# Weights in memory block by block, and the modulation as fused multiply-adds on VectorE at the heads of the first feed-forward's rounds

## The chip, the core and the metric

The kernel runs on one core of a Trainium2 chip. Its engines are TensorE (PE, with the weight loads PEld), VectorE (DVE), ScalarE (ACT), GpSimd (POOL) and SyncE (SP), which issues most loads. The metric is the device time of one execution in microseconds. All weights come from memory in each execution. The arrays that the kernel receives are prepared on the host before the time starts.

## What is computed

Two transformer blocks follow each other, on a sequence of 1024 rows of width 1024. The first mixes dilated attention and a long convolution, and ends with a feed-forward; the second mixes a gated delta rule and a pooling, and has a feed-forward of its own. The second block is modulated: a vector c, and a second one for a context, give six vectors of 1024 that scale and shift its norms.

```
def modulation(cond, w_mod, b_mod):
    m = jax.nn.silu(cond) @ w_mod + b_mod
    return jnp.split(m[..., None, :], N_MOD, axis=-1)
...
    sh1, sc1, gt1, sh2, sc2, gt2 = modulation(c, w_mod, b_mod)
    csh1, csc1, cgt1, csh2, csc2, cgt2 = modulation(c_ctx, w_mod, b_mod)
...
    merged = jax.nn.sigmoid(z_ga) * y_attn + jax.nn.sigmoid(z_gc) * y_conv
    x = x + rms_norm(merged @ w_mix_out[l], g_post_mix[l])
    h = rms_norm(x, g_pre_ffn[l])
    x = x + rms_norm(swiglu_ffn(h, w_ffn_in[l], w_ffn_out[l]), g_post_ffn[l])
```

w_mod is 1024 x 6144, 24 MB, and is multiplied by two columns only. Of the context's six vectors the first two are used. All this is float32.

## The kernel before

A list of steps is written first (the class Plan), and each engine then executes its part of each step in the order of the list. Between engines semaphores tell what is done. So the order in which the plan adds steps is the order of each engine's queue, and an instruction that waits holds all that stand behind it on its engine.

**Weights.** They come in blocks of 512 KB as tiles of 128 x 1024 (`fetch`). A column block is 8 x 128 rows by 128 columns, a row block 2 x 128 rows by 512 columns. SP loads a block into one of three tiles `raw` (L1508). ACT rounds it to `whi` (L1863) and DVE subtracts that from it for `wlo` (L2085); the pair lies in one of five slots. A product in float32 precision is then three products in a faster format, hi by hi, lo by hi, hi by lo. DVE's split gives the `raw` slot free again. `prefetch` adds fetches up to four blocks ahead of the block in use, but not into a slot whose release is not planned yet.

**The modulation.** Its 48 blocks (`w_mod_2`) are column blocks that are not split: PE reads `raw` itself as the stationary side of eight products with the two columns of `context`, two passes each (L1664), and DVE adds the bias (L2118). The `raw` slot is held until PE has used it. `modulate` is called at the end of each of the 16 rounds of `first_mix_outputs` (two halves of eight) and of each of the first 32 of the 44 rounds of the first `feed_forward` (two halves of 22), as long as blocks are left.

**A round of the mixing**: conv_out (eight terms) and attn_out (four terms) on PE, four operations on DVE that gate and add them (`mix`, last of them `m_lo`, L2239), and in between a piece of what runs beside, in half 0 the merging of the second half's attention heads (`merge`, o in L2208, turned on PE in L1675). After each half come the product with w_mix_out, and the residual. **A round of the feed-forward**: gate and up on PE with 24 matmuls each, silu on ACT, the product t on DVE (L2289), `a_hi` on ACT (L1982), `a_lo` on DVE (L2291), then the modulation. The splits of the next round's gate and up stand in front of t in DVE's queue, or behind, as the prefetch found slots. After 22 rounds comes the product with w_ffn_out ("down", L1745), the residual and the norm of the next half.

```
                self.weights_done(gate, gate_full)
                self.prefetch()
                st = self.add("ffn_mul", "ffn", act=1, dve=2, y=two.y, full=two.full, silu=st.act_done, f=f[:, :],
                ...
                self.prefetch()
                self.modulate()
```

Of the kernel before, what the change touches and what calls it, by code (L numbers as in the profile page):

```python
# [13 lines left out]
P = 128  # L14
# [24 lines left out]
DH = 4  # L39
# [111 lines left out]
class Plan:  # L151
# [263 lines left out]
    def setup(self, rows, tap_rows):  # L415
# [34 lines left out]
        self.mods, self.mod_ready = 0, []  # L450
# [35 lines left out]

    def modulated_gain(self, col, gain, index, n):
        st = self.add("mod_gain", "mod", dve=n, ready=self.mod_ready, gain=gain,
# [293 lines left out]
    def first_mix_outputs(self, free):  # L782
# [9 lines left out]
        assert self.cursor == end  # L792
        self.add("row_load", src=broadcast(a["g_post_mix"], D), dst=gain[:, :], free=latest(free), sem="in_gain")
# [112 lines left out]
    def feed_forward(self, free, source, target, gain, shift, gain_ready, post_ready, conv_gate, names, spare=(), then=None):  # L906
# [26 lines left out]
        for half in range(2):  # L933
            a_ready = []
            for j in range(KF):
                gate = self.weights_take(names[0])
# [40 lines left out]
                self.modulate()  # L977
# [680 lines left out]
def tensor_program(pe, plan, sems):  # L1658
# [19 lines left out]
    for st in plan.steps:  # L1678
# [14 lines left out]
        elif kind in ("glu_gate", "glu_up", "gate", "v", "qk", "conv_out_mm", "attn_out_mm", "ffn_gate", "ffn_up", "ffn_side",  # L1693
                      "z", "qkv", "pool", "pool_mix", "conv_mean", "mod"):
# [4 lines left out]
            product(st.y, st.terms).then_inc(sems[st.full[0]], 1)  # L1699
        elif kind == "toep":  # L1700
# [375 lines left out]
def vector_program(dve, plan, sems):  # L2076
    w = Once(dve, sems)
    for st in plan.steps:
# [37 lines left out]
        elif kind == "mod":  # L2116
            w.wait_ge(*st.full)
            dve.tensor_tensor(st.dst, st.y, st.shift, ALU.add).then_inc(sems["mod_dve"], 1)  # L2118
        elif kind == "mod_gain":
            for token in st.ready:  # L2120
                w.wait_ge(*token)
            for col, scale in st.pairs:
                dve.scalar_tensor_tensor(col, scale, 1.0, st.gain, ALU.add, ALU.mult).then_inc(sems["mod_dve"], 1)
# [425 lines left out]

def gates_behind(g, pair):  # L2550
# [4 lines left out]
def column_blocks(w, name, cols, k=KD, width=P):  # L2555

    return [(name, w.rearrange("(k p) n -> p k n", p=P)[:, :, c:c + width], k, width, True) for c in cols]


def row_blocks(w, name, c0, k_all):  # L2560

    return [(name, w.rearrange("(k p) n -> p k n", p=P)[:, k:k + 2, c0:c0 + HALF], 2, HALF, True)
            for k in range(0, k_all, 2)]


def first_plan(a):

    w, plan = a["w_in"][0], []
# [120 lines left out]
```

## Time and profile before

| | us |
|---|---|
| median of three runs | 4504.81 |
| lowest and highest | 4497.71, 4510.28 |
| the profiled execution | 4504.68 |
| its span | 4502.9 |
| PE busy in it | 3906.7 (87%) |
| DVE busy | 2039.4 (45%) |
| ACT busy | 1238.5 (28%) |
| first mixing's outputs, about | 1224 to 1566 |
| first feed-forward, about | 1566 to 2390 |

The profile shows one execution of the program. A span begins with the first and ends with the last instruction; the profiled execution's own time is 1.8 us more. Busy shares say how much an engine works, not which one holds up the rest; for that there are the chain of waits, followed back from the last instruction, and the start times of a repeated instruction from round to round. In rows of the timeline the square bracket tells how long the engine was idle before the row, and what ended that.

### The profile page before, as it was taken

The page shows a single profiled execution, that of the slowest core. Times are in us where ns is not written, and L with a number is a line of the kernel's source. Part 1 is how long each engine was busy: PE and PEld are TensorE (multiplying, and loading weights), DVE is VectorE, ACT ScalarE, POOL GpSimd, SP SyncE. Part 2 cuts the span into 40 slices and gives each one's busy share as a digit, 9 for nine tenths or more (in the row PEclk, how much of TensorE's full clock was granted, in tenths as well). Part 3 has the DMA queues.
Part 4 walks back from the last instruction along what each step waited for, and adds up shares of the span by engine and source line. Part 5 has one row for each costly group of instructions (what it writes and reads, how often), then busy time and mean ns, then how long its engine had stood idle before and what let it go on. Part 6 is the DMA issues. An engine that isn't in the chain of part 4 may idle for free.

```text
span 4502.9 us, 47572 instructions
## 1 busy us (share of the span) xinstructions
PE 3906.7 (87%) x19519; PEld 3232.7 (72%) x19519; DVE 2039.4 (45%) x3405; ACT 1238.5 (28%) x1911; POOL 349.2 (8%) x404
## 2 busy tenths in 40 slices
PE   7699998998498899999995996688987679999997
PEld 5577876877277788878784775578886468877875
DVE  5555254255454432433334544444455444444542
ACT  3133233233323322322223221212211222233321
POOL 1000000000000000000000000333332000000000
PEclk9889989899799999999997996799999789999998
DMA  4411112121254444434333212100001332234332
GB/s 109 81 56 55 48 51 62 44 59 46 90 181 138 157 126 123 139 116 130 97 103 112 75 64 79 59 20 20 20 10 41 111 107 80 85 108 122 102 94 70
DMA packets 419259, 381.45 MB, mean 85 GB/s; under 512 B 15854, under 2 KB 344291, under 8 KB 419044
## 3 DMA queue, kind: packets, MB, share of 16 engines
q1 hardware_dynamic: 395732, 301.65, 22.3%
q0 software_dynamic: 23312, 76.77, 5.7%
q8 instruction: 155, 2.54, 0.2%
q14 instruction: 60, 0.49, 0.0%
HBM read 323.63 MB, written 54.72 MB: 84 GB/s over the span
## 4 chain that ended last, share of the span: by engine, by line
PE 53%; DVE 10%; DMA 5%; ACT 3%; issue 2%; POOL 2%; POOLq 0%; SPq 0%; DVEq 0%; ACTq 0%
PE bank L1664 31%; PE bank L1745 13%; PE bank L1669 8%; DMA x<-scratch_x 2%; POOL C L1650 1%; DVE x L2257 1%; PE bank L1675 1%; DVE acc L2319 1%; DVE wlo L2085 1%; DMA x<-in_x_dram 1%; DVE bank L2254 1%; ACT whi L1863 1%; DVE T L2432 1%; DMA conv<-scratch_conv 0%; DVE A L2412 0%
## 5 line engine op out<-in xcount | busy, mean ns | idle before, releaser
L2085 DVE TENSOR_TENSOR wlo<-raw,whi 128x1024 fp32r<-128x1024 f32 (+1 forms) x421 | 504.1, 1202 | 1026.0 <-ACT whi L1863 1025.0
L1664 PE MATMUL bank<-half_hi,whi 128*128 128x512 f32 x1664 | 666.4, 401 | 30.9 <-DVE wlo L2085 16.7
L1664 PE MATMUL bank<-half_hi,wlo 128*128 128x512 f32 x1664 | 662.2, 398 | 0.0
L1664 PE MATMUL bank<-half_lo,whi 128*128 128x512 f32 x1664 | 661.3, 397 | 0.0
L1863 ACT ACTIVATE whi<-raw 128x1024 fp32r<-128x1024 f32 (+1 forms) x421 | 433.4, 1035 | 597.9 <-PE bank L1745 290.7
L1664 PE MATMUL bank<-h_hi,whi 128*128 128x512 f32 x1024 | 416.4, 407 | 3.0 <-DVE h_lo L2211 1.6
L1664 PE MATMUL bank<-h_hi,wlo 128*128 128x512 f32 x1024 | 410.0, 400 | 0.0
L1664 PE MATMUL bank<-h_lo,whi 128*128 128x512 f32 x1024 | 408.6, 399 | 0.0
L1664 PEld LDWEIGHTS bank<-half_hi,whi 128*128 128x128 f32 x1664 | 316.7, 190 | 105.4 <-DVE wlo L2085 18.1
L1664 PEld LDWEIGHTS bank<-half_lo,whi 128*128 128x128 f32 x1664 | 316.6, 190 | 73.8 <-issue 0.5
L1664 PEld LDWEIGHTS bank<-half_hi,wlo 128*128 128x128 f32 x1664 | 315.7, 190 | 71.9
L2152 DVE SCALAR_TENSOR_TENSOR conv<-u,vec,conv 128x1024 f32<-128x1024 f32 x240 | 307.9, 1283 | 6.3
L1745 PE MATMUL bank<-whi,a_hi 128*128 128x512 f32 x704 | 282.2, 401 | 12.5 <-issue 12.5
L1745 PE MATMUL bank<-whi,a_lo 128*128 128x512 f32 x704 | 279.5, 397 | 0.0
L1745 PE MATMUL bank<-wlo,a_hi 128*128 128x512 f32 x704 | 279.4, 397 | 0.0
L1664 PEld LDWEIGHTS bank<-h_hi,whi 128*128 128x128 f32 x1024 | 198.5, 194 | 47.8 <-issue 3.4
L1664 PEld LDWEIGHTS bank<-h_hi,wlo 128*128 128x128 f32 x1024 | 197.1, 193 | 44.4
L1664 PEld LDWEIGHTS bank<-h_lo,whi 128*128 128x128 f32 x1024 | 197.9, 193 | 42.0
L1745 PEld LDWEIGHTS bank<-whi,a_hi 128*128 128x128 f32 x704 | 133.1, 189 | 44.1 <-issue 13.4
L1664 PE MATMUL bank<-v,turned 128*128 128x65 f32 x560 | 102.7, 336 | 64.9 <-ACT turned L1920 64.4
L1745 PEld LDWEIGHTS bank<-wlo,a_hi 128*128 128x128 f32 x704 | 133.1, 189 | 32.3
L1745 PEld LDWEIGHTS bank<-whi,a_lo 128*128 128x128 f32 x704 | 133.2, 189 | 30.9
(359 smaller groups left out, 5863.1 us busy)
## 6 DMA issues: line engine op xcount, KB each, us to landing
raw<-in_w_in_dram SPq DMA_DIRECT2D x92, 512.0 KB, 3.9
raw<-in_w_ffn_in_dram SPq DMA_DIRECT2D x88, 512.0 KB, 5.4
raw<-in_w_up_dram SPq DMA_DIRECT2D x88, 512.0 KB, 3.8
raw<-in_w_mod_dram SPq DMA_DIRECT2D x48, 512.0 KB, 3.9
raw<-in_w_ffn_out_dram SPq DMA_DIRECT2D x44, 512.0 KB, 3.8
raw<-in_w_down_dram SPq DMA_DIRECT2D x44, 512.0 KB, 3.4
scratch_x<-x POOLq DMA_DIRECT2D x24, 512.0 KB, 3.0
x<-scratch_x SPq DMA_DIRECT2D x24, 512.0 KB, 3.8
```

Of the source, the lines that this page charges most:

```text
L1650: pool.tensor_tensor(st.m["C"][:, :, :], st.m["L"][:, :, :], st.level, ALU.mult).then_inc(sems[f"{st.sem}_pool"], 1)
L1664: done = pe.matmul(out, lhsT, rhs, start=n == 0, stop=n == len(terms) - 1)
L1669: done = pe.matmul(bank[:, h * P:(h + 1) * P], lhsT, rhs, start=True, stop=True)
L1675: done = pe.transpose(bank[:width, n * P:n * P + rows], piece, ident[:rows, :rows])
L1745: done = pe.matmul(st.banks[t][:, :], a, b, start=st.first and n == 0, stop=st.last and n == len(terms) - 1)
L1863: act.activation(st.hi, st.raw, ACT.Copy).then_inc(sems["weight_act"], 1)
L2085: dve.tensor_tensor(st.lo, st.raw, st.hi.bitcast(F32), ALU.subtract).then_inc(sems["weight_dve"], 1)
L2152: dve.scalar_tensor_tensor(st.acc, src, weight, st.acc, ALU.mult, ALU.add).then_inc(done, 1)
L2254: dve.scalar_tensor_tensor(bank[:, :], bank[:, :], inv, st.gain[:, cols], ALU.mult, ALU.mult).then_inc(done, 1)
L2257: dve.tensor_tensor(st.x[:, cols], st.x[:, cols], bank[:, :], ALU.add).then_inc(done, 1)
L2319: dve.scalar_tensor_tensor(st.acc, src, weight, st.acc, ALU.mult, ALU.add).then_inc(done, 1)
L2432: dve.tensor_tensor(x, x, st.banks[n][:, :], ALU.subtract).then_inc(done, 1)
```

## The change

It has two parts.

*Layout.* Eleven weight matrices are rearranged on the host (`laid_out`) so that each block is one stretch of 512 KB in memory, 4 KB for each partition. Before, a column block was read in pieces of 512 bytes, a row block in pieces of 2 KB.

*Modulation.* A block of w_mod_2 is now a row block: 2 x 128 rows by 512 columns. DVE multiplies each of its two 128 x 512 pieces by the context's value of the partition and adds it to an accumulator `mod_acc`, one operation for each piece; in the first four of the twelve column chunks, which both vectors need, there are two accumulators and four operations. Four blocks make a chunk of 512 columns. Then PE sums the accumulators over the partitions with the column of 1/1024 that was there already (4 or 8 products), and DVE multiplies by 1024 and adds the bias (`modulation_sums`). Four blocks (chunk 4) stand at the ends of the odd rounds of half 1 of the mixing, none in half 0, and the other 44 at the heads of the 44 rounds of the first feed-forward; in the list of blocks each stands ahead of its round's gate and up. The chunks with four operations are those of rounds 0 to 15.

The core of the diff:

```diff
     def modulate(self):
         if self.taken == len(self.blocks) or self.blocks[self.taken][0] != "mod":
             return
-        j = self.mods
+        c, kp = divmod(self.mods, KD // 2)
+        c = MOD_ORDER[c]
         self.mods += 1
         block = self.weights_take("mod")
-        b, st = self.project("mod", "mod", 2, [(block.hi[:, k, :], self.context[:, k, :]) for k in range(KD)],
-                             [block.ready, self.context_ready], dve=1, dst=self.mod[:, j, :],
-                             shift=self.v_b_mod[:, j:j + 1].to_broadcast([P, 2]))
-        self.weights_done(block, st.full)
-        self.release(b, st.dve_done)
-        self.mod_ready = [st.dve_done]
+        pair = (0, 1) if c < 2 * KD // 4 else (0,)
+        acc = [self.acc[m][(self.mods - 1) // 4 % len(self.acc[m])] for m in pair]
+        st = self.add("mod", "mod", dve=2 * len(pair), ready=latest(block.ready, self.context_ready), first=kp == 0,
+                      acc=[x[:, :] for x in acc], before=None if kp == 0 else self.mod_last,
+                      free=latest(*[self.acc_free[x.name] for x in acc]) if kp == 0 else [],
+                      terms=[[(m, block.hi[:, k, :], self.context[:, 2 * kp + k, m:m + 1]) for m in pair] for k in range(2)])
+        self.mod_last = st.dve_done
+        self.weights_done(block, self.mod_last)
+        if kp == KD // 2 - 1:
+            self.mod_full.append((c, pair, acc, self.mod_last))
...
+    def modulation_sums(self):
+        while self.mod_full:
+            c, pair, acc, acc_done = self.mod_full.pop(0)
+            b, bank_free = self.take()
+            y = self.bank[b][:, 0:8].rearrange("p (j m) -> p j m", m=2)
+            st = self.add("mod_sum", "modsum", dve=1, bank_free=bank_free, full=self.full(b), acc_done=acc_done,
+                          sums=[(y[:, j, m:m + 1], acc[m][:, j * P:(j + 1) * P], self.mean[:, 0:1]) for j in range(4) for m in pair],
+                          mean_ready=self.mean_ready, dst=self.mod[:, 4 * c:4 * c + 4, 0:len(pair)], y=y[:, :, 0:len(pair)],
+                          shift=self.v_b_mod[:, 4 * c:4 * c + 4].unsqueeze(2).to_broadcast([P, 4, len(pair)]))
+            self.release(b, st.dve_done)
+            for x in acc:
+                self.acc_free[x.name] = [st.full]
+            self.mod_ready = [st.dve_done]
...
             for j in range(KF):
+                self.modulation_sums()
+                self.modulate()
                 gate = self.weights_take(names[0])
...
                 self.prefetch()
-                self.modulate()
...
+        elif kind == "mod_sum":
+            w.wait_ge(*st.acc_done)
+            for token in latest(st.bank_free, st.mean_ready):
+                w.wait_ge(*token)
+            for y, acc, column in st.sums:
+                done = product(y, [(acc, column)])
+            done.then_inc(sems[st.full[0]], 1)
...
         elif kind == "mod":
-            w.wait_ge(*st.full)
-            dve.tensor_tensor(st.dst, st.y, st.shift, ALU.add).then_inc(sems["mod_dve"], 1)
+            done, n = sems["mod_dve"], st.dve
+            for token in latest(st.ready, st.free):
+                w.wait_ge(*token)
+            if st.before:
+                w.wait_ge(*st.before)
+            for k, terms in enumerate(st.terms):
+                if k:
+                    w.wait_ge("mod_dve", n + len(terms))
+                for m, weight, column in terms:
+                    if st.first and k == 0:
+                        dve.tensor_scalar(st.acc[m], weight, column, None, ALU.mult).then_inc(done, 1)
+                    else:
+                        dve.scalar_tensor_tensor(st.acc[m], weight, column, st.acc[m], ALU.mult, ALU.add).then_inc(done, 1)
+        elif kind == "mod_sum":
+            w.wait_ge(*st.full)
+            dve.scalar_tensor_tensor(st.dst, st.y, float(D), st.shift, ALU.mult, ALU.add).then_inc(sems["modsum_dve"], 1)
...
+MOD_ORDER = (4, 0, 1, 2, 3, 5, 6, 7, 8, 9, 10, 11)
...
 def column_blocks(w, name, cols, k=KD, width=P):
 
-    return [(name, w.rearrange("(k p) n -> p k n", p=P)[:, :, c:c + width], k, width, True) for c in cols]
+    return [(name, w[c // P].rearrange("p (k n) -> p k n", k=k), k, width, True) for c in cols]
 
 
 def row_blocks(w, name, c0, k_all):
 
-    return [(name, w.rearrange("(k p) n -> p k n", p=P)[:, k:k + 2, c0:c0 + HALF], 2, HALF, True)
-            for k in range(0, k_all, 2)]
+    return [(name, w[k // 2, c0 // HALF].rearrange("p (k n) -> p k n", k=2), 2, HALF, True) for k in range(0, k_all, 2)]
...
+def by_columns(w):
+
+    k, n = w.shape
+    return w.reshape(k // P, P, n // P, P).transpose(2, 1, 0, 3).reshape(n // P, P, k)
+
+
+def by_rows(w):
+
+    k, n = w.shape
+    return w.reshape(k // (2 * P), 2, P, n // HALF, HALF).transpose(0, 3, 2, 1, 4).reshape(k // (2 * P), n // HALF, P, 2 * HALF)
...
-    mod = a["w_mod_2"][0].rearrange("(k p) n -> p k n", p=P)
-    mods = [("mod", mod[:, :, j * P:(j + 1) * P], KD, P, False) for j in range(6 * KD)]
-    for _ in range(2):
+    plan += column_blocks(a["t_glu"], name, [(GA0, GC0)[slot] - GLU0 + j * P])
+    mods = [("mod", a["t_mod"][k // 2, c].rearrange("p (k n) -> p k n", k=2), 2, HALF, False) for c in MOD_ORDER for k in range(0, KD, 2)]
+    for half in range(2):
         for j in range(KD):
-            plan += column_blocks(a["w_conv_out"][0], "conv_out", [j * P])
-            plan += column_blocks(a["w_attn_out"][0], "attn_out", [j * P], k=4)
-            plan.append(mods.pop(0))
+            plan += column_blocks(a["t_conv_out"], "conv_out", [j * P])
+            plan += column_blocks(a["t_attn_out"], "attn_out", [j * P], k=4)
+            if half == 1 and j % 2:
+                plan.append(mods.pop(0))
...
-            plan += column_blocks(w_in, names[0], [j * P]) + column_blocks(w_in, names[1], [FFN + j * P])
             if between:
                 plan.append(between.pop(0))
+            plan += column_blocks(w_in, names[0], [j * P]) + column_blocks(w_in, names[1], [FFN + j * P])
```

The feed-forward on DVE, rounds 0 to 1 of half 0. Before, from the residual's last operation (L2257; t and a_lo are L2289 and L2291, the modulation L2118):

```order
L2257 TENSOR_TENSOR x1_1_119<-x1_1_119,bank5 128x512 [waits s_resid_dve]
L2085 TENSOR_TENSOR wlo4_0_61<-raw1_0_50,whi4_0_60 128x1024 [waits s_weight_act]
L2289 TENSOR_TENSOR t0_2_143<-g0_2_141,bank2 128x512 [waits s_phase_act,s_phase_dve,s_phase_pe,s_phase_pool,s_bank2,s_ffn_act]
L2291 TENSOR_TENSOR a0_lo_2_146<-t0_2_143,a0_hi_2_145 128x512 [waits s_ffn_act]
L2118 TENSOR_TENSOR mod_0_65<-bank6,vec_0_64 128x2 [waits s_bank6]
L2085 TENSOR_TENSOR wlo0_0_53<-raw0_0_49,whi0_0_52 128x1024 [waits s_weight_act]
L2085 TENSOR_TENSOR wlo1_0_55<-raw1_0_50,whi1_0_54 128x1024 [waits s_weight_act]
L2289 TENSOR_TENSOR t1_2_144<-g1_2_142,bank1 128x512 [waits s_bank1,s_ffn_act]
L2291 TENSOR_TENSOR a1_lo_2_148<-t1_2_144,a1_hi_2_147 128x512 [waits s_ffn_act]
L2118 TENSOR_TENSOR mod_0_65<-bank3,vec_0_64 128x2 [waits s_bank3]
```

After (the splits are L2115, t and a_lo L2333 and L2335, the fused operations L2157 and L2159, the sum's last step L2162):

```order
L2301 TENSOR_TENSOR x1_1_119<-x1_1_119,bank4 128x512 [waits s_resid_dve]
L2162 SCALAR_TENSOR_TENSOR mod_0_65<-bank6,vec_0_64 128x4 [waits s_bank6]
L2157 TENSOR_SCALAR mod_acc1_1_127<-raw0_0_49,context_0_66 128x512 [waits s_raw0]
L2157 TENSOR_SCALAR mod_acc2_1_128<-raw0_0_49,context_0_66 128x512
L2159 SCALAR_TENSOR_TENSOR mod_acc1_1_127<-raw0_0_49,context_0_66,mod_acc1_1_127 128x512 [waits s_mod_dve]
L2159 SCALAR_TENSOR_TENSOR mod_acc2_1_128<-raw0_0_49,context_0_66,mod_acc2_1_128 128x512
L2115 TENSOR_TENSOR wlo3_0_59<-raw1_0_50,whi3_0_58 128x1024 [waits s_weight_act]
L2115 TENSOR_TENSOR wlo4_0_61<-raw2_0_51,whi4_0_60 128x1024 [waits s_weight_act]
L2333 TENSOR_TENSOR t0_2_146<-g0_2_144,bank0 128x512 [waits s_phase_act,s_phase_dve,s_phase_pe,s_phase_pool,s_bank0,s_ffn_act]
L2335 TENSOR_TENSOR a0_lo_2_149<-t0_2_146,a0_hi_2_148 128x512 [waits s_ffn_act]
L2159 SCALAR_TENSOR_TENSOR mod_acc1_1_127<-raw0_0_49,context_0_66,mod_acc1_1_127 128x512 [waits s_mod_dve,s_raw0]
L2159 SCALAR_TENSOR_TENSOR mod_acc2_1_128<-raw0_0_49,context_0_66,mod_acc2_1_128 128x512
```

Before, one short addition stands behind a_lo; now four long operations stand there, and the splits of the next gate and up behind them.

The same rounds on SP, the loads of weights. Before:

```order
L1508 DMA raw2_0_51<-in_w_mod_2_dram 128x8x128 [waits s_weight_dve]
L1508 DMA raw0_0_49<-in_w_ffn_in_dram 128x8x128 [waits s_weight_dve]
L1508 DMA raw1_0_50<-in_w_ffn_in_dram 128x8x128 [waits s_weight_dve]
L1508 DMA raw2_0_51<-in_w_mod_2_dram 128x8x128 [waits s_bank6]
L1508 DMA raw0_0_49<-in_w_ffn_in_dram 128x8x128 [waits s_weight_dve]
L1508 DMA raw1_0_50<-in_w_ffn_in_dram 128x8x128 [waits s_weight_dve]
L1508 DMA raw2_0_51<-in_w_mod_2_dram 128x8x128 [waits s_bank3]
```

After:

```order
L1531 DMA raw1_0_50<-in_t_ffn_in_dram 128x1024 [waits s_weight_dve]
L1531 DMA raw2_0_51<-in_t_ffn_in_dram 128x1024 [waits s_weight_dve]
L1531 DMA raw0_0_49<-in_t_mod_dram 128x1024 [waits s_mod_dve]
L1531 DMA raw1_0_50<-in_t_ffn_in_dram 128x1024 [waits s_weight_dve]
L1531 DMA raw2_0_51<-in_t_ffn_in_dram 128x1024 [waits s_weight_dve]
L1531 DMA raw0_0_49<-in_t_mod_dram 128x1024 [waits s_mod_dve]
L1531 DMA raw1_0_50<-in_t_ffn_in_dram 128x1024 [waits s_weight_dve]
L1531 DMA raw2_0_51<-in_t_ffn_in_dram 128x1024 [waits s_weight_dve]
```

The load of a modulation block waited for a product on PE (a bank's semaphore); it now waits for the modulation before it on DVE (s_mod_dve), and gate and up of the next round stand behind it.

The mixing, half 1, on SP. Before, from round 2 on (`sg` are the gates):

```order
L1508 DMA raw0_0_49<-in_w_mod_2_dram 128x8x128 [waits s_bank1]
L1508 DMA raw1_0_50<-in_w_conv_out_dram 128x8x128 [waits s_weight_dve]
L1508 DMA raw2_0_51<-in_w_attn_out_dram 128x4x128 [waits s_weight_dve]
L1534 DMA sg0_1_139<-scratch_gates 128x512 [waits s_mix_dve]
L1534 DMA sg0_1_139<-scratch_gates 128x512
L1508 DMA raw0_0_49<-in_w_mod_2_dram 128x8x128 [waits s_bank4]
L1508 DMA raw1_0_50<-in_w_conv_out_dram 128x8x128 [waits s_weight_dve]
```

After:

```order
L1531 DMA raw0_0_49<-in_t_conv_out_dram 128x1024 [waits s_mod_dve]
L1531 DMA raw1_0_50<-in_t_attn_out_dram 128x512 [waits s_weight_dve]
L1531 DMA raw2_0_51<-in_t_mod_dram 128x1024 [waits s_weight_dve]
L1531 DMA raw0_0_49<-in_t_conv_out_dram 128x1024 [waits s_weight_dve]
L1557 DMA sg1_1_143<-scratch_gates 128x512 [waits s_mix_dve]
L1557 DMA sg1_1_143<-scratch_gates 128x512
L1531 DMA raw1_0_50<-in_t_attn_out_dram 128x512 [waits s_weight_dve]
L1557 DMA sg0_1_142<-scratch_gates 128x512 [waits s_mix_dve]
L1557 DMA sg0_1_142<-scratch_gates 128x512
L1531 DMA raw2_0_51<-in_t_conv_out_dram 128x1024 [waits s_mod_dve]
```

Here a load of conv_out for every second round (the first and the last row) now waits for a modulation on DVE, where before each modulation's load waited for PE.

## Rows read from the trace of the kernel before

**Rows 1.** The page's busy line of PE: us, share of span, instructions.

```profile
PE 3906.7 (87%) x19519; PEld 3232.7 (72%) x19519; DVE 2039.4 (45%) x3405; ACT 1238.5 (28%) x1911; POOL 349.2 (8%) x404
```

**Rows 2.** Chain of waits, first feed-forward: start, us, what ran.

```profile
1566.22 268.23 PE bank L1664 x1320
...
1986.96 246.57 PE bank L1664 x1128
...
2235.80 12.97 PE bank L1745 x48
```

**Rows 3.** Groups by line and form: busy us, mean ns, idle before.

```profile
L1664 PE MATMUL bank<-context,raw 128*128 128x2 f32 x768 | 88.3, 246 | 0.0
...
L2282 DVE SCALAR_TENSOR_TENSOR t<-g,ffn_taps,t 128x512 f32<-128x512 f32 x88 | 66.2, 752 | 3.1
...
L2279 DVE TENSOR_SCALAR t<-g,ffn_taps 128x512 f32<-128x512 f32 x44 | 21.4, 487 | 40.1 <-ACT g L1969 38.6
```

**Rows 4.** Timeline of DVE, feed-forward rounds without a modulation: start us, us, instruction.

```profile
2122.16 0.69 DVE L2289 TENSOR_TENSOR t<-g,bank 128x512 f32<-128x512 f32 x1 [2.83 <-PE bank L1664]
...
2133.31 0.69 DVE L2289 TENSOR_TENSOR t<-g,bank 128x512 f32<-128x512 f32 x1 [2.83 <-PE bank L1664]
```

**Rows 5.** Timeline of SP, feed-forward rounds with a modulation.

```profile
1601.80 0.37 SPq L1508 DMA_DIRECT2D raw<-in_w_mod_dram  x1
...
1614.73 0.37 SPq L1508 DMA_DIRECT2D raw<-in_w_mod_dram  x1
```

**Rows 6.** Timeline of DVE in the second feed-forward (x2: two in a row).

```profile
3809.12 1.54 DVE L2282 SCALAR_TENSOR_TENSOR t<-g,ffn_taps,t 128x512 f32<-128x512 f32 x2
3812.30 1.23 DVE L2085 TENSOR_TENSOR wlo<-raw,whi 128x1024 fp32r<-128x1024 f32 x1 [1.65 <-ACT whi L1863]
3813.44 0.68 DVE L2289 TENSOR_TENSOR t<-g,bank 128x512 f32<-128x512 f32 x1
```

**Rows 7.** Timeline of ACT, the round of rows 5.

```profile
1609.26 1.07 ACT L1863 ACTIVATE whi<-raw 128x1024 fp32r<-128x1024 f32 x1 [0.57 <-DMA raw<-in_w_ffn_in_dram]
```

**Rows 8.** Timeline of DVE, the same round.

```profile
1610.36 1.23 DVE L2085 TENSOR_TENSOR wlo<-raw,whi 128x1024 fp32r<-128x1024 f32 x1 [0.42 <-ACT whi L1863]
1613.11 0.69 DVE L2289 TENSOR_TENSOR t<-g,bank 128x512 f32<-128x512 f32 x1 [1.53 <-PE bank L1664]
1614.50 0.69 DVE L2291 TENSOR_TENSOR a_lo<-t,a_hi 128x512 fp32r<-128x512 f32 x1 [0.70 <-ACT a_hi L1982]
1615.11 0.15 DVE L2118 TENSOR_TENSOR mod<-bank,vec 128x2 f32<-128x2 f32 x1
```

**Rows 9.** Busy us by window: PE, PEld, DVE, ACT, POOL, clock, DMA share, GB/s.

```profile
1579.00:1582.00 3.00, 3.00 (x15) 2.44 (x14) 0.00 (x0) 0.43 (x1) 0.00 (x0) 1.00 1.17 304
5.00:10.00 5.00, 0.00 (x0) 0.00 (x0) 0.00 (x0) 0.00 (x0) 5.00 (x10) 1.00 1.01 393
...
1271.00:1283.00 12.00, 10.85 (x59) 8.92 (x58) 10.21 (x17) 3.21 (x5) 0.00 (x0) 1.00 0.54 152
```

**Rows 10.** DMA issues by tile: count, KB, median us to landing.

```profile
raw<-in_w_up_dram SPq DMA_DIRECT2D x88, 512.0 KB, 3.8
...
raw<-in_w_down_dram SPq DMA_DIRECT2D x44, 512.0 KB, 3.4
```

**Rows 11.** Timeline of DVE, mixing half 0, rounds 2 and 3.

```profile
1264.97 0.69 DVE L2239 TENSOR_TENSOR m_lo<-sg,m_hi 128x512 fp32r<-128x512 f32 x1 [0.70 <-ACT m_hi L1954]
...
1276.87 0.69 DVE L2239 TENSOR_TENSOR m_lo<-sg,m_hi 128x512 fp32r<-128x512 f32 x1 [0.70 <-ACT m_hi L1954]
```

**Rows 12.** Timeline of SP behind mixing half 0.

```profile
1299.96 11.05 SPq L1508 DMA_DIRECT2D raw<-in_w_mix_out_dram  x5
1312.11 0.37 SPq L1529 DMA_DIRECT2D conv<-scratch_conv  x1
```

**Rows 13.** Timeline of SP, mixing half 1.

```profile
1463.05 0.38 SPq L1508 DMA_DIRECT2D raw<-in_w_mod_dram  x1
...
1473.14 0.38 SPq L1508 DMA_DIRECT2D raw<-in_w_mod_dram  x1
```

More of the change, by code:

```diff
@@ L792, in first_mix_outputs @@
         assert self.cursor == end
+        self.acc = [[self.place(f"mod_acc{i}", [P, HALF]) for i in range(2)], [self.place("mod_acc2", [P, HALF])]]
+        self.acc_free = {x.name: latest(free) for group in self.acc for x in group}
+        self.after_mod = self.cursor
         self.add("row_load", src=broadcast(a["g_post_mix"], D), dst=gain[:, :], free=latest(free), sem="in_gain")
@@ L2574, in first_plan @@
         base = g * NH * HD
-        plan += row_blocks(w, "v", 2 * ATTN_W + base, KD)
+        plan += row_blocks(a["t_v"], "v", base, KD)
         for pair in range(NH // 2):
-            plan += column_blocks(w, "q", [base + pair * P]) + column_blocks(w, "k", [ATTN_W + base + pair * P])
+            plan += column_blocks(a["t_qk"], "q", [base + pair * P]) + column_blocks(a["t_qk"], "k", [ATTN_W + base + pair * P])
             if pair % 2:
@@ L2580, in first_plan @@
             for name, slot, j in gates_behind(g, pair):
-                plan += column_blocks(w, name, [(GA0, GC0)[slot] + j * P])
+                plan += column_blocks(a["t_glu"], name, [(GA0, GC0)[slot] - GLU0 + j * P])
     name, slot, j = GATES[-1]
-    plan += column_blocks(w, name, [(GA0, GC0)[slot] + j * P])
-    mod = a["w_mod_2"][0].rearrange("(k p) n -> p k n", p=P)
-    mods = [("mod", mod[:, :, j * P:(j + 1) * P], KD, P, False) for j in range(6 * KD)]
-    for _ in range(2):
+    plan += column_blocks(a["t_glu"], name, [(GA0, GC0)[slot] - GLU0 + j * P])
@@ L2591, in first_plan @@
         for c in range(2):
-            plan += row_blocks(a["w_mix_out"][0], "mix_out", c * HALF, KD)
-    return plan + ffn_plan(a["w_ffn_in"][0], a["w_ffn_out"][0], ("ffn_gate", "ffn_up", "ffn_down"), mods)
+            plan += row_blocks(a["t_mix_out"], "mix_out", c * HALF, KD)
+    return plan + ffn_plan(a["t_ffn_in"], a["t_ffn_out"], ("ffn_gate", "ffn_up", "ffn_down"), mods)
 def second_plan(a):
-    w = a["w_in_2"][0]
-    plan = row_blocks(w, "z", 3 * DW, KD)
+    plan = row_blocks(a["t_z"], "z", 0, KD)
@@ L2606, in second_plan @@
     for _ in range(2):
         for c in range(2):
-            plan += row_blocks(a["w_out_2"][0], "w_out", c * HALF, KD)
-    return plan + ffn_plan(a["w_up_2"][0], a["w_down_2"][0], ("up_gate", "up", "down"))
+            plan += row_blocks(a["t_out"], "w_out", c * HALF, KD)
+    return plan + ffn_plan(a["t_up"], a["t_down"], ("up_gate", "up", "down"))
 def ffn_plan(w_in, w_out, names, between=()):
@@ L2634, in schedule @@
     x1 = p.first_mix_outputs(free)
-    free = p.begin_phase(p.after_half)
+    free = p.begin_phase(p.after_mod)
     p.add("row_load", src=broadcast(a["g_post_ffn"], D), dst=p.post[:, :], free=latest(free), sem="in_post")
@@ L2676 @@
     arrays, arg = {}, {}
-    for name, value in {**inputs, **constants()}.items():
+    tiled = ("w_in", "w_conv_out", "w_attn_out", "w_mix_out", "w_ffn_in", "w_ffn_out", "w_mod_2", "w_in_2", "w_out_2", "w_up_2",
+             "w_down_2")
+    kept = {name: value for name, value in inputs.items() if name not in tiled}
+    for name, value in {**kept, **laid_out(inputs), **constants()}.items():
         value = np.ascontiguousarray(value)
```

32 lines of the change are left out of this document (22 added, 10 removed).

## The prediction

> **What bounds the kernel now.** I read the page first: TensorE (PE) is busy 87% of the span, VectorE (DVE) less than half [rows 1]. Then the chain of waits over the stages that hold a modulation: the two halves of the first feed-forward are two unbroken PE pieces of 268 and 247 us, broken by the residual and the norm [rows 2]. So in these stages PE sets the pace, and the modulation is on it. Groups by line and form give 768 PE instructions for 48 modulations, 16 each [rows 3]. What one costs there is best read from the round times: DVE's gate-times-up product comes every 11.15 us in the rounds without a modulation [rows 4], and SP issues the modulation's load every 12.93 us in the rounds with one [rows 5]. The difference, **1.78 us of PE per modulation**, is what the change takes away.
>
> **The change part by part.** *PE.* 48 x 1.78 = 85.4 us go, and 48 additions of 0.15 us on DVE with them [rows 8]. Added are 64 products with a two-pass fp32 column that sum over partitions. By the row of the removed ones, 88.3 us over 768, an instruction is 0.115 us of PE, so 64 x 2 x 0.11 = 14 us come back, mostly at the heads of rounds. If PE still set the pace everywhere, the time would fall by 71 us.
>
> *The loop that the change closes in the feed-forward.* The raw ring has three slots and a round takes three blocks, so the load of the modulation of round j+1 waits for the slot that the modulation of round j holds. Before, PE released that slot at the end of its round, and gate and up of the next round were queued behind on SP; all of it was back long before PE needed it. Now DVE releases it, after two or four fused operations at the head of the round; SP then issues modulation, gate and up in that order; ScalarE (ACT) and DVE split gate and up; and on DVE the product t and a_lo of round j stand behind those splits, and the next modulation behind a_lo. That is a ring DVE, SP, DMA, ACT, DVE, with a period of its own:
> - two dependent fused operations on 128x512, 1.54 us [rows 6] (one alone 0.75 [rows 3]);
> - from the issue of the modulation's load to ACT's split of the third block: 1609.26 - 1601.80 = 7.46 us before [rows 5, 7];
> - from there to DVE's split 1.10 [rows 7, 8]; from the split to the next DVE operation 1.14 [rows 6]; from t to a_lo 1.39, from a_lo to the next operation 0.61 [rows 8].
>
> Without the loads this is 5.8 us with the release. With 7.46 us of loads the period would be 13.25 us, more than PE's 11.15. So what the first part of the change, the layout, does to the loads decides.
>
> *The layout.* A column block now comes in pieces of 4 KB per partition where it came in 512 B pieces, a row block in 4 KB for 2 KB. A stretch of the 512 B loads moved 304 GB/s with the DMA engines full (share 1.17); the x loads at the start, 4 KB rows, 393 GB/s at share 1.01 [rows 9]. Three blocks are 1.573 MB: 5.2 us at the one rate, 4.0 us at the other, and with the ramp the saving is 1.2 to 1.5 us. The landing times agree in direction: the single loads of w_up in 512 B pieces take 3.8 us, those of w_down in 2 KB pieces 3.4 us [rows 10], that is 0.4 us per block, 1.2 for three. I take 1.45, towards the upper end, since 4 KB is past w_down's 2 KB: 6.0 us from issue to the third split. The Trainium skill ("DMA: Bandwidth & Descriptors", Specifications) puts the least transfer for line rate at 512 B, by which the old pieces would already be full speed and the layout would give nothing. The rows speak against that: the same full engines moved 29% more in 4 KB pieces. What the rule would give is the second rival.
>
> So the period is 5.8 + 6.0 = **11.8 us with two operations**. With four, two accumulators alternate; four operations lie between 2.7 (0.67 each, no waiting) and 3.08 us (twice the dependent pair), I take 2.9: **13.15 us**. Both are over PE's 11.15, so PE falls from the bound to 0.65 or 2 us idle in each round; the 71 us become slack, and the sums over partitions lie in that slack too.
>
> *Sum for half 0* (16 rounds of four operations, 6 of two). PE's piece starts at 1566.22, one split of 1.25 us behind the residual, so DVE is free for the first modulation at 1564.95. From there 16 x 13.15 + 6 x 11.8 = 281.2; ten operations open a chunk as a plain multiply, 0.49 for 0.75 us [rows 3], -2.6; the last round's way to PE, by the same pieces, about +0.7. The down product then starts at 1844.2, against 1834.45 and some 0.6 of issue: **+9 us**. *Half 1* (22 of two): 1986.96 - 1.25 + 22 x 11.8 - 1.3 + 0.7 = 2244.7 against 2235.8 [rows 2]: **+9 us**. Before, round 0 and half of round 1 had run beside the residual; now the first modulation stands behind the residual on DVE and its loop starts there.
>
> *First mixing, half 0.* Its eight modulations go from PE. Rounds 1 to 3 do not profit: there m_lo comes every 11.9 us by DVE's merging of heads (12 us windows with PE idle for 1.15 [rows 9, 11]). Rounds 4 to 7 do, 3 x 1.78 = 5.3, and the conv_out block is fetched without the modulation's load ahead of it, about 2.5 more. What follows is the load of the conv rows, which SP issues at 1312.11 behind five mix_out loads [rows 12]; it moves up with m_lo: **-8 us**. Bounds: 0 if those loads, not m_lo, hold it, -12.5 if all seven rounds profit.
>
> *First mixing, half 1.* Before, 10.09 us per round on PE [rows 13]. Without modulations a pair of rounds would take PE 16.6. But the load of the second round's conv_out takes the slot of a modulation that stands at the end of the odd round on DVE: a loop like the one above over two rounds, about 19.3 us for 20.2. The first round that counts starts when DVE has finished the residual in both kernels. Some 3 us are won in three pairs, and the x loads that follow give part back: **0**, bounds -10 and +4.
>
> *Elsewhere.* The layout shortens each weight load by 0.4 to 0.5 us. In the other stages PE is the bound and weights are prefetched, so only the first block of a stage shows: a few of them, **-3**, bounds 0 and -15. The profiled run is 4504.68 us against a span of 4502.9, so 1.8 us lie around it and it stands on the median of 4504.81. Sum: 4504.7 + 9 + 9 - 8 + 0 - 3 = **4511 us**, with +-0.3 us per round of the loop, the load's uncertainty, worth 13 us either way.
>
> **The rivals.** (1) *PE stays the bound:* loads so much faster, or fused operations so much shorter, that the loop is under 11.15. It needs 0.65 us less in 28 rounds and 2 us less in 16. For it: the busy DMA engines here are shared by three loads only. Against it: the fixed part, 5.8 us, is measured piece by piece. Full size: 4504.7 - 71 = 4434; with only the two-operation rounds freed (28 x 0.65 = 18) 4493. (2) *The layout gives nothing, slower:* loads stay at 7.46 us, period 13.25 and 14.6, 44 x 1.45 = 64 more: 4575. For it: packets per partition may not be the limit of a load; against it the rows on the two rates. It decides from 0.4 us per round, where the sum passes +13.5 us. (3) *The layout pays elsewhere:* first blocks and the x loads between halves share the DMA engines with weights; 20 to 30 us less in all, 4485.
>
> **How the numbers follow.** A measurement of this kernel tells about 0.3%, 13.5 us, from no change. The forecast has 0.58: within it 0.05 faster, 0.36 same, 0.17 slower, since its centre lies 6 us above the median. Rival 1 in full 0.12 and in part 0.06 (on the edge of same, most of it faster), rival 2 0.14, rival 3 0.10. Faster 0.27, same 0.39, slower 0.34. The range leaves out the full rival 1 and the far end of rival 2: 4455 to 4570.
>
> **What would show it.** In the changed kernel: DVE's product t every 11.8 us in late rounds and 13.15 in the first sixteen; SP's modulation load issued right behind DVE's last fused operation; the idle time of ACT ended by the ffn_in loads; PE idle before each gate, released by DVE's wlo; three loads from issue to third split in 6.0 us; in mixing half 0 no PE row with the context. If t comes every 11.15 to 11.3, rival 1 holds; if 13.2 and more in late rounds, rival 2. The forecast would also be wrong if PE's short waits cost it the granted clock: a window with 1.15 us idle in 12 kept 1.00 [rows 9], so I give that no term, but 2 us in 13 is beyond it.

## The result, and the profile after

The changed kernel takes 4537.06 us (median of four runs, 4536.26 to 4545.71) where the kernel before takes 4507.55. The ratio is 1.0073, 95% interval 1.0059 to 1.0087: **slower by 0.7%**, 30 us. The forecast was 4511, with no difference the likeliest (0.39) and slower next (0.34); the sign is that of its centre, the size is not.

The profiled execution of the changed kernel took 4545.71 us, its span is 4543.9, so this trace is some 9 us above the median and 41 above the trace before. Where the two traces stand apart, at events that both have:

| event | before | after | difference |
|---|---|---|---|
| load of the conv rows, first half | 1145.00 | 1140.92 | -4 |
| the same, second half [rows 12] | 1312.11 | 1303.28 | -9 |
| last x load of the residual ahead of the feed-forward | 1557.53 | 1549.88 | -8 |
| first down product of half 0 | 1835.04 | 1850.87 | **+16** |
| last x load of the residual of half 0 | 1978.53 | 1996.18 | +18 |
| first down product of half 1 [rows 2] | 2235.80 | 2275.93 | **+40** |
| end of the span | 4502.9 | 4543.9 | +41 |

So the two stretches of gate and up lose 23 us each, and hardly anything else does. Of each 23, 8 lie ahead of PE's first matmul (in half 0 it starts 16.9 us behind the start of the last x load, before 8.7) and 15 in the rounds and their end. In the page's chain of waits, the engines' shares of the span before and after:

```profile
PE 53%; DVE 10%; DMA 5%; ACT 3%; issue 2%; POOL 2%; POOLq 0%; SPq 0%; DVEq 0%; ACTq 0%
PE 41%; DVE 13%; DMA 10%; ACT 4%; issue 3%; POOL 2%; SPq 1%; POOLq 0%; DVEq 0%; ACTq 0%
```

The chain itself, in order of time (start us, us, what): where before one PE piece of 268 us stood [rows 2], each round now has its load of weights on the chain, with ACT's and DVE's pieces too short to be listed in between.

```profile
1614.95 5.80 DMA raw<-in_t_ffn_in_dram
1628.25 4.64 DMA raw<-in_t_ffn_in_dram
1641.63 4.85 DMA raw<-in_t_ffn_in_dram
...
2128.61 5.37 DMA raw<-in_t_ffn_in_dram
2140.63 5.51 DMA raw<-in_t_ffn_in_dram
```

PE's waits from 1540 to 2330 us (engine, line, what ended it: us in total, times, longest) are 86.8 us in all; before, they were 17.5. Of the 72.6, 43.5 are the openings of the two halves (21.7 and 21.8; before 7.8 and 6.5) and 29 the rounds; the 14.2 stand ahead of the two down products.

```profile
PE bank L1687 <- DVE wlo L2115: 72.6, 29, 21.8
PE bank L1775 <- issue: 14.2, 2, 7.5
```

One turn of the ring with two fused operations, from half 1, first on DVE (timeline: start us, us, instruction; the row of 2138.22 is the modulation, those of 2145.58 and 2147.26 the splits of the next gate and up, 2148.40 and 2149.78 t and a_lo):

```profile
2138.22 1.53 DVE L2159 SCALAR_TENSOR_TENSOR mod_acc<-raw,context,mod_acc 128x512 f32<-128x512 f32 x2
2145.58 1.23 DVE L2115 TENSOR_TENSOR wlo<-raw,whi 128x1024 fp32r<-128x1024 f32 x1 [5.83 <-ACT whi L1893]
2147.26 1.22 DVE L2115 TENSOR_TENSOR wlo<-raw,whi 128x1024 fp32r<-128x1024 f32 x1 [0.45 <-ACT whi L1893]
2148.40 0.68 DVE L2333 TENSOR_TENSOR t<-g,bank 128x512 f32<-128x512 f32 x1
2149.78 0.69 DVE L2335 TENSOR_TENSOR a_lo<-t,a_hi 128x512 fp32r<-128x512 f32 x1 [0.70 <-ACT a_hi L2012]
```

The loads of the same turn, from SP's timeline:

```profile
2139.78 0.33 SPq L1531 DMA_DIRECT2D raw<-in_t_mod_dram  x1
2140.15 0.91 SPq L1531 DMA_DIRECT2D raw<-in_t_ffn_in_dram  x2
```

The second of the two splits on ACT, of up:

```profile
2146.16 1.06 ACT L1893 ACTIVATE whi<-raw 128x1024 fp32r<-128x1024 f32 x1 [0.62 <-DMA raw<-in_t_ffn_in_dram]
```

SP issues the modulation's load 0.03 us after the fused operations end. From there 6.38 us to ACT's split of the third block, 1.10 to DVE's, 1.14 to t, 1.38 to a_lo, and 0.61 to the next modulation: 12.2 us a round, and t, which waited for PE in every round before [rows 4, 8], has no wait of its own left. So PE, and its clock, is not on this ring. In the rounds with four operations t comes at 1623.01 and 1636.38: 13.4 us.

### The profile page after: what moved, and what is told of

It is laid out like the page before. It is cut to its first block, busy times and chain, and to the rows that moved or that the text cites. A ratio compares the mean times of both kernels' runs of the same rounds, so it can differ in the third digit from the quotient of the medians.

```text
span 4543.9 us, 46380 instructions
## 1 busy us (share of the span) xinstructions
PE 3869.9 (85%) x18879; PEld 3179.2 (70%) x18879; DVE 2120.2 (47%) x3497; ACT 1239.5 (27%) x1911; POOL 349.2 (8%) x404
## 4 chain that ended last, share of the span: by engine, by line
PE 41%; DVE 13%; DMA 10%; ACT 4%; issue 3%; POOL 2%; SPq 1%; POOLq 0%; DVEq 0%; ACTq 0%
PE bank L1687 19%; PE bank L1775 13%; PE bank L1692 8%; DMA raw<-in_t_ffn_in_dram 5%; DMA x<-scratch_x 2%; DVE mod_acc L2159 2%; ACT whi L1893 2%; POOL C L1673 1%; DVE wlo L2115 1%; DVE x L2301 1%; PE bank L1698 1%; DVE acc L2363 1%; DMA raw<-in_t_conv_out_dram 1%; DMA x<-in_x_dram 1%; DVE t L2333 1%
## 5 line engine op out<-in xcount | busy, mean ns | idle before, releaser
L2115 DVE TENSOR_TENSOR wlo<-raw,whi 128x1024 fp32r<-128x1024 f32 (+1 forms) x421 | 504.1, 1202 | 1037.7 <-ACT whi L1893 1036.1
```

The lines of the kernel that those rows point to most:

```text
L2115: dve.tensor_tensor(st.lo, st.raw, st.hi.bitcast(F32), ALU.subtract).then_inc(sems["weight_dve"], 1)
```

## The experiments

The theory: the loss is the ring that the held `raw` slot and SP's order close over DVE, and everything on it counts in full. The rivals: DVE's added work as such, PE's clock in the waits, or the new layout.

**The layout alone** (e1): the modulation stays on PE as before, its blocks as column blocks. The lines show where its list of blocks differs from the changed kernel's.

```diff
-            if half == 1 and j % 2:
-                plan.append(mods.pop(0))
+            plan.append(mods.pop(0))
...
-        "t_ffn_out": by_rows(inputs["w_ffn_out"][0]), "t_mod": by_rows(inputs["w_mod_2"][0]),
+        "t_ffn_out": by_rows(inputs["w_ffn_out"][0]), "t_mod": by_columns(inputs["w_mod_2"][0]),
```

> The new layout alone, with the modulation on PE as before. Theory (the loss comes from the ring that the modulation on DVE closes through the raw slot, and the layout only shortens loads): PE stays the bound in the feed-forward, rounds stay at 12.93 us; 4490 to 4505 us, 0 to 15 under before. From SP's issue of the modulation to ACT's split of the third block 6.3 us, before 7.46. Rival (the contiguous blocks themselves disturb other stages): over 4515 us.

4491.58 us against 4505.22 in the same batch, ratio 0.9975 (0.9966 to 0.9984): 14 us faster, as the theory had it. Rounds with a modulation still take 12.93 us, PE's. From issue to the third split it is 6.60 and 6.50 us (1641.48 to 1648.08, 1654.41 to 1660.91). In these two traces most of what is won lies ahead of the mixing's outputs: the first load of the conv rows is issued at 1132.91, before at 1145.00.

**The modulation on DVE, in the old layout** (e2): the same plan, the blocks read from the arrays as they were.

> The modulation on DVE as in the changed kernel, with the weights in their old layout, so that column blocks come in 512 B pieces and row blocks in 2 KB pieces. Theory (the ring sets the period, loads are a term of it): issue to third split 7.2 us for 6.35, so 0.9 us more in each of 44 rounds, periods 13.0 and 14.2; 40 us over the changed kernel and some more from other stages, 4580 to 4590 us. Rival (the ring is not the bound; DVE's own work and the ends of the halves make the loss): within 10 us of the changed kernel, 4527 to 4547 us.

4603.4 us, ratio 1.0221 (1.0206 to 1.0236). The layout is worth 14 us to the kernel whose rounds PE sets, and 66 us to the one with the ring (4603.4 against 4537.1). DVE's timeline shows it: t is 13.49 us apart in the two rows below and 13.3 on average in the rounds of half 1 (12.9 to 14.0), against 12.2. The loss was more than expected: from issue to third split is mostly 7.4 to 7.5 us (1644.20 to 1651.58), not 7.2, so the 44 rounds hold some 47 us, and e1's 14 for the rest of the kernel come on top.

```profile
2129.29 0.68 DVE L2333 TENSOR_TENSOR t<-g,bank 128x512 f32<-128x512 f32 x1
...
2142.78 0.68 DVE L2333 TENSOR_TENSOR t<-g,bank 128x512 f32<-128x512 f32 x1
```

**Two operations for four** (e4):

```diff
+        used, pair = pair, (0,)
         st = self.add("mod", "mod", dve=2 * len(pair), ...
-            self.mod_full.append((c, pair, acc, self.mod_last))
+            self.mod_full.append((c, used, [acc[0]] * len(used), self.mod_last))
```

> The changed kernel with two fused operations for four in the rounds 0 to 15: the context's column of the modulation is left out, and c's result stands in its place. Theory (the ring): 1.35 us less in 16 rounds, 21 us less, 4513 to 4519 us, and t every 12.1 us there as in the late rounds. Rival (DVE has slack there, the loss is elsewhere): 4535 to 4540 us.

4520.07 us, 17 less than the changed kernel where 21 were expected, 1 us above the range given. In its trace t comes every 12.1 us in these rounds, for 13.4. And yet DVE is busy for less than half of them in the changed kernel (18.83 of 40 us from 1600 to 1640): an engine with that much idle time decides, because its operations stand on the ring.

**The modulation between the splits and t** (e3): one line moved, and the order of the blocks in the list.

```diff
-                self.modulate()
                 gate = self.weights_take(names[0])
...
                 self.prefetch()
+                self.modulate()
                 st = self.add("ffn_mul", ...
...
-            if between:
-                plan.append(between.pop(0))
             plan += column_blocks(w_in, names[0], ...
+            if between:
+                plan.append(between.pop(0))
```

> One thing moved: each modulation of the feed-forward stands between the splits of a later round's gate and up and the product t, and its block behind gate and up in the list. DVE does the same work. Theory (the ring): t, a_hi and a_lo, 2 us, leave the ring, and its period falls to 1.5 + 6.35 + 1.1 + 1.15 = 10.1 us with two operations, under PE's 11.15, and to 11.5 with four; t of the last round is no longer behind four splits of w_ffn_out. 16 x 1.8 + 28 x 0.95 = 55 us and up to 14 us at the ends less than the changed kernel: 4465 to 4485 us, t every 11.15 to 11.3 us in the late rounds. Rival (DVE's added work, or the clock that PE loses by waiting): 4525 to 4540 us.

4463.36 us, ratio 0.9911 (0.9897 to 0.9926): 74 us less than the changed kernel with the same work on every engine, and 42 less than before. In DVE's timeline t has its wait for PE back, every 11.15 us, and the splits and the modulation stand in that time:

```profile
2130.21 0.69 DVE L2333 TENSOR_TENSOR t<-g,bank 128x512 f32<-128x512 f32 x1 [5.00 <-PE bank L1687]
2131.60 0.70 DVE L2335 TENSOR_TENSOR a_lo<-t,a_hi 128x512 fp32r<-128x512 f32 x1 [0.70 <-ACT a_hi L2012]
2132.55 2.36 DVE L2115 TENSOR_TENSOR wlo<-raw,whi 128x1024 fp32r<-128x1024 f32 x2 [0.25 <-ACT whi L1893]
2134.82 1.53 DVE L2159 SCALAR_TENSOR_TENSOR mod_acc<-raw,context,mod_acc 128x512 f32<-128x512 f32 x2
2141.36 0.69 DVE L2333 TENSOR_TENSOR t<-g,bank 128x512 f32<-128x512 f32 x1 [5.00 <-PE bank L1687]
```

This rules out DVE's added work as the cause, and the new layout with it. It does not test PE's clock apart, since PE's waits go too; against the clock stands that t does not wait for PE in the changed kernel's rounds. The terms gave 69 us at most, so it is a little more than they hold.

**SP's order** (e8): the held slot stays, only the issuing engine of the modulation's load changes (with semaphores of its own for these loads).

```diff
-        if kind == "fetch":
+        if kind == "fetch" and st.split:
             ...
             sp.dma_start(st.view, st.src).then_inc(sems[st.sem], 16)
...
+        elif kind == "fetch" and not st.split:
+            for token in st.raw_free:
+                w.wait_ge(*token)
+            pool.dma_start(st.view, st.src).then_inc(sems[st.sem], 16)
```

> The changed kernel with the 48 loads of modulation blocks issued by POOL in place of SP. The raw slot is still held until DVE's fused operations are done, DVE's order and work are the same; only gate and up are no longer queued behind the modulation's load on SP. Theory (it is SP's order that puts gate and up behind the modulation before): the ring shrinks to slot, load and fused operations, some 6 us, and PE is the bound again, 11.15 us a round, with sums 0.5 to 1 us in every fourth: half 0 some 40 us less, half 1 some 20, ends up to 7: 4465 to 4490 us. Rival (the held slot alone, with DVE's order, closes the ring): 4525 to 4540 us.

4483.52 us, ratio 0.9946 (0.9927 to 0.9965), 54 us less than the changed kernel. DVE's order is the changed kernel's, and by its timeline the rounds are PE's, 11.15 us, with PE busy for all of 1612 to 1796 and of 1996 to 2196 us:

```profile
1657.80 0.69 DVE L2338 TENSOR_TENSOR t<-g,bank 128x512 f32<-128x512 f32 x1 [6.26 <-issue]
1659.19 0.69 DVE L2340 TENSOR_TENSOR a_lo<-t,a_hi 128x512 fp32r<-128x512 f32 x1 [0.70 <-ACT a_hi L2017]
1659.80 2.86 DVE L2164 SCALAR_TENSOR_TENSOR mod_acc<-raw,context,mod_acc 128x512 f32<-128x512 f32 x4
1662.57 2.36 DVE L2120 TENSOR_TENSOR wlo<-raw,whi 128x1024 fp32r<-128x1024 f32 x2
1668.95 0.69 DVE L2338 TENSOR_TENSOR t<-g,bank 128x512 f32<-128x512 f32 x1 [4.02 <-issue]
```

The modulation's load in the same round, from POOL's timeline:

```profile
1662.96 0.53 POOL L1605 DMA_DIRECT2D raw<-in_t_mod_dram  x1 [12.86 <-DVE mod_acc L2164]
```

POOL still waits for DVE before it loads (12.86 us here), and this holds up no one else. What cost the time was gate and up behind that wait on SP, not the wait.

**The end of a half** (e7): in round 21 the splits of w_ffn_out stand behind t and a_lo, by holding the prefetch back until the product is planned.

> The changed kernel; in round 21 of each half the splits of the first w_ffn_out blocks stand behind t and a_lo on DVE, not in front of them. Nothing else. Theory (t of round 21 waits for splits whose block lands 10 us after the last modulation, and PE's down product waits for it, 7.5 and 6.7 us): 3 to 6 us less in each half, 6 to 12 us in all, 4525 to 4531 us. Rival (the down product waits for its weights anyway): within 4 us of the changed kernel.

PE's wait ahead of the down product shrinks from 7.5 to 3.7 us in half 0, and of the two stretches of gate and up (from the last x load to the first down product, 301.0 and 279.8 us in the changed kernel) 296.2 and 276.1 are left, 8 us less in all. But the time is 4537.53 us, ratio 1.0072 (1.0055 to 1.0088), no different, with runs from 4529 to 4542. That is **inconclusive**: the trace shows the mechanism, the time does not bear out its worth.

**The sums behind up** (e5): in e3 the rounds with a sum over partitions take 12.9 us, t at 1639.66 and 1652.58. The idea was that PE's sum at the round's head waits there for DVE.

```diff
-                self.modulation_sums()
                 gate = self.weights_take(names[0])
...
                 self.weights_done(up, two.full)
+                self.modulation_sums()
```

> The kernel of e3_between with PE's sums over partitions put behind up of the round instead of at its head. In e3 a round with a sum takes 12.9 us for 11.15, because PE waits at its head for a modulation that DVE has not finished. Theory: 9 such rounds, 1.7 us each, 15 us less: 4445 to 4452 us, and all rounds at 11.15 to 11.5 us. Rival (the sums cost PE's own time, wherever they stand): 4460 us or more.

4456.41 us, ratio 0.9899 (0.9878 to 0.9920): 7 less than e3, half of what was expected, and with runs from 4453 to 4474 not clear of e3 by the time alone. The trace shows what it is. PE's waits for the modulation in e3, from 1540 to 2330 us:

```profile
PE bank L1687 <- DVE mod_acc L2159: 8.8, 2, 4.5
```

These are two waits only, one in the opening rounds of each half (4.5 us at 1589.01, 4.4 at 1967.92), and e5 has neither; its waits for wlo are 2.1 us more. The other sums do not wait, in e3 either. They cost PE's own time, as the rival had it and as the prediction had put it (16 instructions of 0.11 us for eight products). The row of one, e5:

```profile
1646.98 1.84 PE L1687 MATMUL bank<-mean,mod_acc 128*128 128x1 f32 x16
```

So four rounds with four operations and one such sum take 4 x 11.15 + 1.77 = 46.4 us of PE, in e3 (t 1652.58 to 1698.95), in e5 (1604.81 to 1651.18) and in e8 (1611.44 to 1657.80) alike, 11.6 on average; PE is busy for all of 1600 to 1680 us in e5. With two operations they take 45.5 us in both, since a sum of four products costs 0.88. What bounds these rounds is PE again, no ring, and behind the opening rounds the place of the sum does not matter.

**The mixing's four modulations** (e6, left out; e9, moved among the w_ffn_out blocks of half 0):

```diff
-            if half == 1 and j % 2:
-                plan.append(mods.pop(0))
...
+            for i, block in enumerate(row_blocks(w_out, names[2], c * HALF, KF)):
+                plan.append(block)
+                if between and half == 0 and c == 1 and i in (2, 4, 6, 8):
+                    plan.append(between.pop(0))
...
                 self.weights_done(block, full[3])
                 self.prefetch()
+                self.modulate()
```

> As e5, with the four modulations of the mixing's half 1 left out (chunk 4 of the modulation takes the values of chunk 5). It prices them. Theory (they close a ring over two rounds, and PE waits for it): the stretch from the load of the conv rows to the x loads of the residual, 244.6 us in e3, falls by 6 to 12 us, 4434 to 4445 us. Rival (the stretch is set by DVE behind the residual and by the loads that follow, with or without them): within 4 us of e5.

4443.89 us, 12.5 less than e5. The stretch from the second load of the conv rows to the last x load, 246.6 us in the changed kernel, 245.4 before and 241.3 in e5, is 225.8 without them. So the four cost about what PE had been spared there, and for the same reason: in the changed kernel SP issues the load of conv_out for rounds 2 and 4 right behind a modulation on DVE (1411.75 and 0.75, then 1412.53; 1430.02 and 1.53, then 1431.58), 19 us for a pair of rounds. The modulations on DVE, changed kernel:

```profile
1411.75 0.75 DVE L2159 SCALAR_TENSOR_TENSOR mod_acc<-raw,context,mod_acc 128x512 f32<-128x512 f32 x1
...
1430.02 1.53 DVE L2159 SCALAR_TENSOR_TENSOR mod_acc<-raw,context,mod_acc 128x512 f32<-128x512 f32 x2
```

The loads on SP, changed kernel:

```profile
1412.53 0.33 SPq L1531 DMA_DIRECT2D raw<-in_t_conv_out_dram  x1
...
1431.58 0.33 SPq L1531 DMA_DIRECT2D raw<-in_t_conv_out_dram  x1
```

> The kernel of e5 with the four modulations of the mixing moved into the first feed-forward's half 0, each behind a block of w_ffn_out in the second half of its columns. Theory: the stretch of the mixing gives the 12 us that e6 gave, and down, where PE is the bound and DVE works a third of the time, hides them: 4440 to 4448 us. Rival (a modulation among the w_ffn_out blocks holds up the next ones through the slots): 4452 to 4465 us.

4444.1 us, ratio 0.9857 (0.9836 to 0.9878): as fast as without them. The down stretch takes 128.1 us in e9 as in e5 (1784.68 to 1912.79, 1801.27 to 1929.38). **This version beats both kernels**, before by 1.4%.

**Both remedies** (e10): e9 with the modulation loaded by POOL.

> The kernel of e9 with the modulation blocks loaded by POOL. Theory: the rounds of four operations, 11.6 us by the ring in e5, fall to PE's 11.15: 16 x 0.45 = 7 us less than e9, 4433 to 4441 us. Rival (POOL's queue issues later or slower than SP's): at or above e9.

4444.41 us, the same as e9. Between the sums the rounds do fall to 11.15 us (t at 1643.32, 1654.47, 1665.62), but four of them with a sum still take 46.4 us (1634.34 to 1680.71), as in e9 (1635.10 to 1681.47): the 11.6 us were PE's own, with its sums, and there was nothing to win. The two stretches of gate and up are 253.0 and 245.4 us against e9's 255.7 and 246.9; 4 us in the trace are under what these runs tell apart (4439 to 4449).

## Why the prediction was right, and where it missed

*Right: the mechanism.* The ring was derived piece by piece from rows of before, and each piece has its measured fellow: two operations 1.53 (1.54), ACT's split to DVE's 1.10 (1.10), split to t 1.14 (1.14), t to a_lo 1.38 (1.39), a_lo to the modulation 0.61 (0.61), four operations 2.86 to 2.9 (2.9). Rival 1, PE staying the bound, is excluded by the chain of waits and by e3 and e8, in which it does become the bound: with that ring opened, and in e9 with the mixing's too, 65 us are won over before, the layout's 14 among them. That leaves 51 of the 71 that the prediction counts where PE sets the pace everywhere; the rest was not looked for. Its 14 us for the sums are borne out by e3 and e5 (1.77 for eight products, 0.88 for four). Rival 2 is e2: without the faster loads the period is 13.3 us on average, as worked out (13.25). Rival 3 is e1: the layout alone wins 14 us, less than the 20 to 30 that this rival wants. That the time lies in the range says less: the range is 115 us wide, and its centre saw 6 of the 30 us.

*Missed by size: the load.* It was put at 6.0 us from issue to third split; in five rounds read it is 6.23 to 6.67, the middle one 6.36, and over the 42 rounds that have such loads 6.15 to 7.82, on average 6.5. It was worked out from the rate of the x loads at the start, 393 GB/s [rows 9]. The two rates alone give 5.2 - 4.0 = 1.2 us of saving; for the ramp that made 1.2 to 1.5 of it, and for the 1.45 taken from that, no row was shown. And the weights do not reach that rate in the same layout of 4 KB pieces; in the ring's loads the DMA engines are not even full (changed kernel, busy time by window: PE, PEld, DVE, ACT, POOL, clock, DMA share, GB/s):

```profile
1616.00:1619.00 3.00, 3.00 (x14) 2.40 (x14) 0.00 (x0) 0.00 (x0) 0.00 (x0) 1.00 0.91 362
2129.00:2132.00 3.00, 3.00 (x15) 2.42 (x14) 0.00 (x0) 0.00 (x0) 0.00 (x0) 1.00 0.94 350
```

The lower end of the prediction's saving, 1.2 us, which the landing times of single blocks give too [rows 10], makes 6.26 and was the better choice. On 44 rounds 0.35 us are 15 us, 0.5 us 22. The Trainium skill ("DMA: Bandwidth & Descriptors", Specifications) has line rate from 512 B on; e1 and e2 against their fellows show the larger pieces faster in the rounds read, by 0.9 to 1.1 us for three blocks, so the rule does not describe these loads.

From the first modulation of a half to its last, half 0 takes 278.0 us (1557.10 to 1835.07) where the same terms give 266.8, half 1 257.1 (2003.04 to 2260.17) where they give 246.5: 11 us each. At 6.5 us the load makes about 10 of it in each half, three slow loads of 7.3 to 7.8 us included; in the first round of half 0 the loading of ACT's table (1.28 us at 1567.07) comes on top.

*Missed: the end of a half*, "the last round's way to PE", +0.7. The last modulation starts at 1835.07, down at 1850.87, 15.8 us later, not 12.5. Round 21 has no gate and up behind it but four splits of w_ffn_out, and t stands behind the fourth, whose block lands late since three slots hold the first three (DVE's timeline of the changed kernel):

```profile
1835.07 1.53 DVE L2159 SCALAR_TENSOR_TENSOR mod_acc<-raw,context,mod_acc 128x512 f32<-128x512 f32 x2
1841.50 3.72 DVE L2115 TENSOR_TENSOR wlo<-raw,whi 128x1024 fp32r<-128x1024 f32 x3 [4.90 <-ACT whi L1893]
1847.56 1.23 DVE L2115 TENSOR_TENSOR wlo<-raw,whi 128x1024 fp32r<-128x1024 f32 x1 [2.34 <-ACT whi L1893]
1848.71 0.68 DVE L2333 TENSOR_TENSOR t<-g,bank 128x512 f32<-128x512 f32 x1
1850.08 0.69 DVE L2335 TENSOR_TENSOR a_lo<-t,a_hi 128x512 fp32r<-128x512 f32 x1 [0.70 <-ACT a_hi L2012]
```

3 us for each half. With the 11 us of the rounds that makes the 14 us by which each half exceeds its forecast of +9 in this trace.

*The mixing.* Half 0 was given -8; between the two loads of the conv rows it takes 162.4 us for 167.1, -5, inside its bounds. Half 1 was given 0 and is 246.6 for 245.4. That balance was read as harmless; e6 shows it as a price of 12 us in the time, a ring of its own that ate what PE was spared. "Elsewhere", -3, was small: e1 wins 14 us in all. The first load of the conv rows comes at 1132.9 to 1141.8 in the ten traces in the new layout and at 1145.0 and 1150.7 in the two in the old one, so 3 to 12 us of that lie in the first projections, where PE had been taken for the bound; which loads it is was not looked for.

*The clock.* The prediction left open whether waits of 2 us in 13 cost PE its granted clock. They do at times (PE in the changed kernel):

```profile
1635.28 0.50 PE L1687 MATMUL bank<-half_hi,whi 128*128 128x512 f32 x1 [2.42 <-DVE wlo L2115]
...
1636.75 0.63 PE L1687 MATMUL bank<-half_hi,wlo 128*128 128x512 f32 x1
```

Behind this wait seven matmuls take 0.63 us for 0.39, at 1.2 GHz for 2.4, and the granted clock is 0.88 from 1634 to 1648 and 0.96 from 1600 to 1640 (before 1.00). In the rounds this falls in time that the ring leaves to PE. At the down products it counts: behind waits of 7.5 and 6.7 us the clock is 0.67 and 0.54 over the first 6 us, before 1.00 and 0.72, and the first 48 matmuls take 13.20 and 13.92 us, before 11.44 (from 1835.04) and 12.97 [rows 2], so 2.7 us in all.

## What to carry to other kernels

Work that is taken from the busiest engine can cost more than it saves where it holds a buffer: ask who releases the slot, what stands behind that release on the issuing queue, and whether the engine that releases it waits in turn for those loads. Add up that ring and compare it with the bound engine's round before counting any saving; and when a ring is too long, move instructions out of it, or the load to another queue, before making them faster. A term of such a ring counts once in every round, so take its size from the nearest like transfer, not from the fastest one in the trace, and add nothing to it that no row shows. And before a remedy is put on a round that looks too long, look whether the busiest engine is idle in it at all.

## What the runs showed of the hardware

Contiguous blocks of 4 KB per partition moved at 337 to 388 GB/s by windows of 3 us in the feed-forward, the x loads of the start at 393 and 403; why the weights stay under these at a DMA share of 0.90 to 0.99 is open. PE that waits up to 2.4 us in rounds of 12 to 13 had a granted clock of 0.96 and 0.98 over windows of 40 and 100 us (1600 to 1640, 2100 to 2200), between its levels of 1.2 and 2.4 GHz; behind the waits of 7.5 and 6.7 us it was 0.67 and 0.54 over 6 us. Eight products that sum two 128x512 accumulators over the partitions, 16 instructions, cost a round 1.77 us where PE bounds it, at its head (e3, e8) or behind up (e5).
